# Output-gate products of a two-block decoder layer: which row pairs are multiplied with seven products, and in which unit their sums are read

## The diff under test

Both groups now use the third, fifth and seventh pair of rows (units 2, 4 and 6). Before, og0 used units 3 and 5 and og1 used units 1, 3 and 5. Both sums move from the slot of unit 6 to that of unit 7, the group's last.

```diff
-        add("og%d" % i, w_in, KC, [(6144 + 1024 * i, 1024)], "wide", "h1", chunk=2, seven=PAIRS["h1"][1 - i:])
+        add("og%d" % i, w_in, KC, [(6144 + 1024 * i, 1024)], "wide", "h1", chunk=2, seven=PAIRS["h1"])
...
-    ("og0", 0): ["gla_out0", "gla_out1"], ("og0", 1): ["gla_out2", "gla_out3"], ("og0", 6): ["og0_sums"],
-    ("og0", 4.5): ["gla_rstd"], ("og1", 2): ["gla_gate0"], ("og1", 4): ["gla_gate1"], ("og1", 6): ["og1_sums"],
+    ("og0", 0): ["gla_out0", "gla_out1"], ("og0", 1): ["gla_out2", "gla_out3"], ("og0", 7): ["og0_sums"],
+    ("og0", 4.5): ["gla_rstd"], ("og1", 2): ["gla_gate0"], ("og1", 4): ["gla_gate1"], ("og1", 7): ["og1_sums"],
...
-PAIRS = {"h1": (1, 3, 5), "ac": SEVEN}
+PAIRS = {"h1": (2, 4, 6), "ac": SEVEN}
```

## What the kernel has to compute

```python
z = h @ w_in                       # h: 256 x 2048, w_in: 2048 x 12304
z_sg, q, k, v, og, g_lr, m_a, m_b = jnp.split(z, idx, axis=-1)   # og: 2048 columns
...
o = gla_chunked(q, k, v, log_a)
o = rmsnorm(o, gla_norm_g) * jax.nn.silu(og.reshape(B, S, GLA_HEADS, GLA_HEAD_V))
y_b = o.reshape(B, S, GLA_DV)
merged = jax.nn.sigmoid(m_a) * (y_a @ w_proj_a) + jax.nn.sigmoid(m_b) * (y_b @ w_proj_b)
return merged @ w_out
```

## Where the time went without the edit

| | us |
|---|---|
| median of 3 runs | 2051.65 (2051.42 to 2052.24) |
| the profiled execution, its own time | 2051.32 |
| its span, first to last instruction | 2049.5 |
| TensorE busy | 2040.4 (100% of the span) |
| VectorE busy | 1564.2 (76%) |
| ScalarE busy | 999.4 (49%) |

### Profiler output for the unedited kernel

The page is one execution under the profiler, slowest core; times in us unless marked ns, Lnnn a source line. Parts: engine busy times, 40 slices in busy tenths (PEclk is TensorE's granted clock), DMA queues, the critical chain, the costliest instruction groups (busy, mean ns, idle before and its releaser), DMA issues.

```text
span 2049.5 us, 26607 instructions
## 1 busy us (share of the span) xinstructions
PE 2040.4 (100%) x10773; PEld 1755.2 (86%) x10773; DVE 1564.2 (76%) x1921; ACT 999.4 (49%) x1000; POOL 16.0 (1%) x34
## 2 busy tenths in 40 slices
PE   9999999999999999999999999999999999999999
PEld 7888888888888888888888888888888888888987
DVE  5777786569756767678988887888886768987776
ACT  6444363455444455555555544445454434454642
POOL 0000000000000000000000000000000000000000
PEclk9999999999999999999999999999999999999999
DMA  9766656546656765565656565555666654554462
GB/s 334 220 186 195 192 167 212 180 146 201 185 185 225 268 234 190 170 201 172 209 180 204 185 205 192 196 190 183 205 206 238 189 170 143 187 183 145 143 244 105
DMA packets 294249, 397.99 MB, mean 194 GB/s; under 512 B 18944, under 2 KB 223792, under 8 KB 292464
## 3 DMA queue, kind: packets, MB, share of 16 engines
q1 hardware_dynamic: 290000, 375.28, 56.3%
q0 software_dynamic: 3408, 18.92, 2.5%
q10 hardware_dynamic: 720, 2.11, 0.3%
HBM read 392.09 MB, written 4.19 MB: 193 GB/s over the span
## 4 chain that ended last, share of the span: by engine, by line
PE 97%; DVE 1%; DMA 1%; ACT 1%; issue 0%; SPq 0%; DVEq 0%; ACTq 0%
PE ps L736 90%; PE pm L736 6%; PE pm L739 1%; DMA raw<-in_w_in 0%; DVE wl L1909 0%; DMA xin<-in_x_by_features 0%; DVE cv L1917 0%; ACT wh L1316 0%; ACT xt L1316 0%; DVE up L2092 0%; DVE yA L1909 0%; ACT cv L1316 0%; DVE up L1909 0%; ACT L1316 0%; DVE xt L1917 0%
## 5 line engine op out<-in xcount | busy, mean ns | idle before, releaser
L1909 DVE TENSOR_TENSOR wl<-raw,wh 128x2048 fp32r<-128x2048 f32 (+2 forms) x373 | 787.6, 2127 | 244.6 <-ACT wh L1316 181.3
L1316 ACT ACTIVATE wh<-raw 128x2048 fp32r<-128x2048 f32 (+1 forms) x357 | 663.8, 1873 | 295.2 <-PE ps L736 240.5
L736 PE MATMUL ps<-xt,wh 128*128 128x512 f32 (+2 forms) x2736 | 638.3, 390 | 0.2 <-ACT wh L1316 0.2
L736 PEld LDWEIGHTS ps<-xt,wh 128*128 128x128 f32 (+1 forms) x2736 | 505.3, 188 | 101.2 <-issue 0.7
L736 PE MATMUL ps<-wh,xt 128*128 128x512 f32 x1530 | 371.2, 391 | 2.0 <-ACT wh L1316 2.0
L736 PEld LDWEIGHTS ps<-xt,wl 128*128 128x128 f32 x2704 | 336.3, 192 | 7.0
L736 PE MATMUL ps<-xt,wl 128*128 128x256 f32 x2704 | 338.7, 283 | 0.0
L736 PEld LDWEIGHTS ps<-wh,xt 128*128 128x128 f32 x1530 | 285.1, 188 | 62.0 <-DVE xt L1917 2.3
L736 PE MATMUL ps<-wl,xt 128*128 128x512 f32 x765 | 194.9, 390 | 0.4 <-DVE wl L1909 0.4
L736 PEld LDWEIGHTS ps<-wl,xt 128*128 128x128 f32 x765 | 143.4, 188 | 31.2 <-DVE wl L1909 1.6
L1316 ACT ACTIVATE cv<-up,vt 128x256 f32<-128x256 f32 x88 | 52.5, 601 | 220.3 <-DVE up L1909 220.3
(11 more groups left out here) (438 smaller groups left out, 1705.5 us busy)
## 6 DMA issues: line engine op xcount, KB each, us to landing
raw<-in_w_in SPq DMA_DIRECT2D x146, 1024.0 KB, 5.4
raw<-in_ffn_w_up SPq DMA_DIRECT2D x84, 1024.0 KB, 5.2
raw<-in_ffn_w_down SPq DMA_DIRECT2D x43, 1024.0 KB, 5.1
raw<-in_w_out SPq DMA_DIRECT2D x32, 1024.0 KB, 5.1
raw<-in_w_proj_b SPq DMA_DIRECT2D x16, 1024.0 KB, 5.4
raw<-in_w_proj_a SPq DMA_DIRECT2D x8, 1024.0 KB, 5.4
raw<-in_xa_wk SPq DMA_DIRECT2D x4, 1024.0 KB, 5.6
raw<-in_xa_wq SPq DMA_DIRECT2D x4, 1024.0 KB, 5.3
```

Source lines behind the costliest of these rows:

```text
L736: return p.matmul(out, l, r, start=start, stop=stop, skip_group_check=share)
L1316: return a.activation(out, in_, func, bias=bias, scale=scale)
L1909: return v.tensor_tensor(out, a, b, op)
```

## A guess before measuring

TensorE was taken to bound the kernel, with VectorE having almost nothing to spare. A 0.68 us gain against waits of 1.88, 1.38 and 1.03 gave +3.61 us: 2055.3 us, range 2053.6 to 2057.5.

## Measured

About level: a run takes 0.18% more time than it did.

The changed kernel takes 2055.36 us (median of 20 runs, 2054.81 to 2056.57) against 2051.62 us before (median of 20, 2051.14 to 2052.35): 3.74 us more, a ratio of 1.0018 with a 95% interval of 1.0011 to 1.0025. The forecast was 2055.3, or +3.6. By the forecast's bound of 0.2% it counts as no change; it is slower all the same, since the interval leaves out 1.

What follows compares the result with a forecast made beforehand.

Steps and rivals of the forecast that it cites:

- bound of 0.2%: Whole kernel: about 0.2% (4.1 us, to 2055.75) is what a measurement can tell from no change.
- The gain: TensorE in og0: six seven-product units instead of five win 0.68 us, all of it on the path.
- VectorE's queue through og0: VectorE in og0: last differences start at 458.45, sums at 468.72, first pair of adds at 471.50.
- First end: og0 to og1: TensorE waits 1.88 us for the first pair of adds, 1.38 us more for the second.
- Second end: og1 to mb0: TensorE loses 1.03 us because the first pair of adds runs until 517.11.
- rival of the late transfer: ScalarE's high part of og1 unit 1 waits for its transfer, delaying copy and sums: 2.0 us more, 2057.3; chance 0.22.
- signs of being wrong: Changed profile: no TensorE wait there, sums waiting for ScalarE behind a DMA, or a granted clock under 1.00.
- The sum: Whole kernel: -0.68 + 1.88 + 1.38 + 1.03 = +3.61 us, giving 2055.3 against 2051.65.
- lower bound: Three TensorE waits end at nothing if ScalarE's 3.24 us of squares were out of VectorE's way.
- The clock: TensorE's clock expected to stay at 1.00; rival: it halves for 16 matmuls behind the second pause, 2058.9; chance 0.05.

Runs made afterwards that it cites:

- e1: Changed kernel with the sums moved back to the slot of unit 6: 2055.03 us, 3.48 over the kernel before.
- e5: Changed kernel, but VectorE does both pairs of adds first and the next group's unit 0 low part behind them: 2054.87 us, 3.35 over before.
- e6: e5 with the sums moved back to the slot of unit 6: 2051.16 us, 0.36 below the kernel before, ratio 0.9998.
- e3: Changed kernel with og0 using only units 4 and 6 as seven-product units: 2053.43 us, 1.88 over the kernel before.

## Review

### Why the prediction was right

- **The gain, 0.68 us.** Measured 0.67 in og0 (45.56 against 46.23 us).
- **VectorE's queue through og0.** Corrected by the 0.55 us of the later start, the differences of unit 2 were put at 436.42, and are at 436.43; those of unit 4 at 448.82 (448.64); those of unit 6 at 459.00 (458.75); the sums at 469.27 (469.06); the first pair of adds at 472.05 (471.83). Nearly all of the 0.2 us is there at unit 4 (0.18) and comes from ScalarE: from the first square to the high part behind the four it took 3.06 us (441.90 to 444.96 in its timeline), where the forecast had 3.24.
- **First end.** Forecast 1.88 and 1.38 us; measured 473.27 - 471.66 = 1.61, and 480.39 - 473.27 = 7.12 for og1's first unit against 5.67 (41.71 in all less the other seven units, rows 2 and 3), so 1.45 more. The adds were 0.2 earlier, and TensorE resumes 0.15 us after them instead of the 0.2 that I took.
- **og1.** The differences start at 480.88 and 502.63 (forecast with the shift 481.11 and 502.87), 10.88 us apart in the mean, as in rows 6.
- **Second end.** Forecast 1.03; measured 517.33 - 516.44 = 0.89 ahead of the first matmul, and the first 32 matmuls take 7.83 us instead of 7.42 (rows 3), since the second bank is waited for after the first of them: 1.30 in all. From the last differences to the sums it took 11.09 us (513.72 - 502.63), 0.37 more than rows 6 had: the transfer landed that much later. This is the rival of the late transfer, in place, at about half of the 0.7 us that it put on this end. So one of the forecast's signs of being wrong, sums that wait for ScalarE behind a DMA, did appear at both ends (0.26 and 0.99 us), but not at the size that would have decided.
- **The sum.** -0.67 + 1.61 + 1.45 + 1.30 = 3.69, against 3.61 forecast and 3.71 in the stretch. That it fits to a tenth is in part luck: the first wait was put 0.27 us too long and the one at mb0 0.27 too short, and the two errors cancel.

One step of the forecast was right in its number and too simple in its cause. It carried VectorE's queue and took the time from last differences to sums from dw00 as one number, 10.27 us. In that number two paths end within 0.3 us of each other, as rows 8 and 9 show (0.17 us of waiting for ScalarE's copy). The forecast says as much only in its rivals, where an early transfer "gains nothing". e1 and e5 show that at the first end taking away either one leaves a wait (1.45 and 1.61 us), and e6 that without both it is gone. The forecast's lower bound, that the waits end at nothing if ScalarE's squares were out of VectorE's way, was not tried. e3 comes nearest to it: its last differences start 1.85 us earlier, counted from og0's start, the transfer and the copy come earlier with them, and the first pair of adds is in time, but the second is still waited for (0.60 us).

**The clock** did not fall in the changed kernel: its 20 executions all have a mean of 1.00. TensorE's granted clock, columns as in rows 2, over all of the stretch with the three pauses in the changed kernel:

```profile
426.00:517.00 91.00, 87.84 (x386) 71.82 (x384) 74.92 (x75) 50.82 (x50) 0.00 (x0) 1.00 0.51 169
```

87.84 us busy of 91.00, at 1.00, the 2.4 GHz level. The prediction weighs a warning of the Trainium skill, "TensorE: Matmul & The Clock Gate", section "HAM oscillation — how this bites in real kernels". The kernel that the section describes had longer waits between its bursts of matmuls than there are here, so the warning isn't tested by these pauses, and the prediction read it too widely when it let it price them. Here two pauses of 1.6 and 1.5 us with 1.8 us of matmuls between them left the clock at 1.00. The 0.999 in five executions of e5, the kernel with the longest single wait in this stretch (1.86 us), may be a fall of the clock, but no trace shows it.

### What to carry to other kernels

Where matmuls set the time and another engine is 94% busy beside them, a step that is worth tenths of a us in matmuls must be weighed by where its follow-up work stands in that engine's queue: count what stands ahead of the instruction that TensorE waits for next, and how many TensorE units cover it. A chain of waits names the path that came last; look for the second path that ends within a few tenths of it before you take one away, since removing either alone may give next to nothing, and for the instruction from which both start. And a loss of this kind is often one of order: the same instructions, with the sums a unit earlier and low parts that are wanted later put behind the adds that TensorE waits for, gave it all back.

### What the runs showed that was not expected

Executions of the same or nearly the same program reach og0 up to 0.85 us apart (425.55 in the kernel before, 426.40 in e6), and spans carry that: 2053.8 against 2049.5 is 4.3 us, where the stretch gives 3.71 and the medians 3.74. An effect of this size is read from a stretch between two landmarks, not from spans. And after a pause the first group of eight matmuls takes 2.08 us instead of 1.98, some 0.1 us more than the pause itself.
